# First chunk's keys by input tile, a tree of adds for the squares of x, and half of the values' low parts on VectorE

**Profile.** One profiled execution on the slowest core, in us unless ns is written; L12 is line 12 of the kernel. 1 busy time (PEld: TensorE's weight loads), 2 busy tenths in 40 slices (PEclk: granted clock), 3 DMA queues, 4 the chain that ended last, 5 costly groups with the idle time before them and its releaser, 6 DMA issues. The chain is left out here.

```text
span 598.1 us, 10949 instructions; the slowest of 8 cores (592.0 to 598.1 us)
## 1 busy us (share of the span) xinstructions
PE 571.2 (95%) x4254; PEld 544.4 (91%) x4254; DVE 366.9 (61%) x589; ACT 307.2 (51%) x499; POOL 274.6 (46%) x168
## 2 busy tenths in 40 slices
PE   6999999999999988988979999999999999999995
PEld 5799799899998987988979899999999999999995
DVE  2564865565814655778787977587555545554553
ACT  5826044045142623168947688587645455545432
POOL 3941030030007877247535464688655655565401
PEclk9999999999999998999979999999999999999997
DMA  8675442533565797999876990483955544554001
GB/s 230 199 209 180 150 165 109 170 125 128 150 239 157 191 230 175 211 283 210 195 170 147 241 261 2 150 286 113 328 192 207 209 140 180 213 192 160 2 1 71
DMA packets 50443, 104.22 MB, mean 174 GB/s; under 512 B 5404, under 2 KB 25532, under 8 KB 50236
## 3 DMA queue, kind: packets, MB, share of 16 engines
q1 hardware_dynamic: 50104, 103.26, 58.1%
q10 hardware_dynamic: 288, 0.27, 0.1%
HBM read 84.32 MB, written 19.19 MB: 173 GB/s over the span
## 5 line engine op out<-in xcount | busy, mean ns | idle before, releaser
L201 POOL TENSOR_TENSOR w_lo<-w_raw,w_hi 128x1024 fp32r<-128x1024 f32 (+1 forms) x72 | 174.0, 2428 | 131.8 <-ACT w_hi L194 123.7
L194 ACT ACTIVATE w_hi<-w_raw 128x1024 fp32r<-128x1024 f32 (+1 forms) x72 | 75.3, 1057 | 55.2 <-PE psum L86 46.1
L84 PE MATMUL psum<-h_hi,w_hi 128*128 128x258 f32 x352 | 100.1, 284 | 0.0
L86 PE MATMUL psum<-h_hi,w_lo 128*128 128x258 f32 x352 | 99.6, 283 | 0.0
L85 PE MATMUL psum<-h_lo,w_hi 128*128 128x258 f32 x352 | 99.2, 282 | 0.0
L1035 POOL TENSOR_TENSOR p_lo<-p_sb,p_hi 128x516 fp32r<-128x516 f32 x37 | 49.2, 1334 | 55.6 <-ACT p_hi L1176 55.2
L84 PE MATMUL psum<-w_hi,x_hi 128*128 128x260 f32 x256 | 73.1, 286 | 0.0
L86 PE MATMUL psum<-w_hi,x_lo 128*128 128x260 f32 x256 | 72.3, 283 | 0.0
L85 PE MATMUL psum<-w_lo,x_hi 128*128 128x260 f32 x256 | 72.0, 281 | 0.0
L85 PEld LDWEIGHTS psum<-h_lo,w_hi 128*128 128x128 f32 x352 | 66.8, 190 | 0.0
L84 PEld LDWEIGHTS psum<-h_hi,w_hi 128*128 128x128 f32 x352 | 66.6, 189 | 0.0
(11 more groups left out here) (197 smaller groups left out, 1559.9 us busy)
## 6 DMA issues: line engine op xcount, KB each, us to landing
w_raw<-in_w_up SPq DMA_DIRECT2D x44, 512.0 KB, 6.0
dn_raw<-in_w_down SPq DMA_DIRECT2D x22, 512.0 KB, 4.5
v_d<-v_st SPq DMA_DIRECT2D x16, 512.0 KB, 2.8
w_raw<-in_w_own SPq DMA_DIRECT2D x16, 512.0 KB, 7.2
v_h<-v_d SPq DMA_DIRECT2D x8, 1024.0 KB, 8.7
x_raw<-in_x_chunks SPq DMA_DIRECT2D x15, 512.0 KB, 6.8
k_hi_d<-k_hi SPq DMA_DIRECT2D x16, 256.0 KB, 2.3
k_lo_d<-k_lo SPq DMA_DIRECT2D x16, 256.0 KB, 3.3
```

What stands on the lines that cost most here:

```text
L84: nc.tensor.matmul(out, l_hi, r_hi, start=start and n == 0, stop=False)
L86: last = nc.tensor.matmul(out, l_lo, r_hi, start=False, stop=stop and n == len(parts) - 1)
L194: self.nc.scalar.activation(hi, raw, ACT.Copy).then_inc(self.hi_ready, 1)
L201: self.nc.gpsimd.tensor_tensor(lo, raw, hi.bitcast(F32), ALU.subtract).then_inc(self.split, 1)
```

**Timings so far.**

| | before |
|---|---|
| median of 3 runs | 603.08 us (600.86 to 605.54) |
| the profiled execution's own time | 599.93 us |
| its span, slowest core (all cores) | 598.1 us (592.0 to 598.1) |
| PE (TensorE matmul) busy | 571.2 us, 95% |
| DVE (VectorE) busy | 366.9 us, 61% |
| ACT (ScalarE) busy | 307.2 us, 51% |
| POOL (GpSimd) busy | 274.6 us, 46% |

**Computes.**

```python
h = rmsnorm(x, g_mix[l])
z = h @ w_in[l]                      # conv gates, q, k, v and the forget gates in one product
...
y_attn = fox_attention(q, k, v, log_f)
mix = concatenate([rmsnorm(y_conv, g_conv_out[l]), rmsnorm(y_attn, g_attn_out[l])], axis=-1)
x = x + mix @ w_o[l]
h = rmsnorm(x, g_ffn[l])
u = causal_dwconv(h @ w_up[l], w_ffn_conv[l])
a, g = u[..., :D_FF], u[..., D_FF:]
x = x + (silu(g) * a) @ w_down[l]
return rmsnorm(x, g_final)
```

**Modification.** The key weights of the chunks are laid out by rows of w_in (input tiles c) and not by key tiles, two rows to a slab, and are loaded, rounded and subtracted in that order. For the first chunk TensorE takes one input tile c after the other and adds its products to all four key tiles, in four PSUM banks; the row sum of squares stands between the products of the last c. The sum of the eight squared tiles is made by three adds in place, of 4, 2 and 1 tiles, in every chunk, and not by one reduction. VectorE makes the low parts of the first half of the value weights (two slabs) after the first sum, and GpSimd those of the second half, after that sum. In the last chunk the loads of the next weights wait for all eight slabs to be split.

```diff
     def keys(self, t):
-        cols = slice(t * C * P, (t + 1) * C * P)
-        return [w[:, cols].rearrange("p (c n) -> p c n", n=P) for w in (self.k_hi, self.k_lo)]
+        cols = slice(t * P, (t + 1) * P)
+        return [w[:, 0:C * KT * P].rearrange("p (c n) -> p c n", n=KT * P)[:, :, cols] for w in (self.k_hi, self.k_lo)]
+
+    def key_rows(self, s):
+        cols = slice(s * C * P, (s + 1) * C * P)
+        return [w[:, cols].rearrange("p (c n) -> p c n", n=KT * P) for w in (self.k_hi, self.k_lo)]
 
     def own_x(self):
         if s < K_SLABS:
-            return self.a["w_k"][s], raw, *self.keys(s)
+            raw = slot[:, 0:C * P].rearrange("p (c n) -> p c n", n=KT * P)
+            return self.a["w_k"][2 * s:2 * s + 2].rearrange("c p n -> p c n"), raw, *self.key_rows(s)
         if s < KV_SLABS:
             half, part = (s - K_SLABS) // 2, (s - K_SLABS) % 2
...
-            src, raw, _, _ = half_views(s, half)
-            sp.dma_start(raw, src).then_inc(slabs.loaded[s] if half else half_loaded[s], DMA)
-
-        def first_high(act, s, half):
-            _, raw, hi, _ = half_views(s, half)
-            act.wait_ge(slabs.loaded[s] if half else half_loaded[s], DMA)
+        def half_views(half):
+            return [t[:, half, :] for t in slabs.views(0)]
+
+        def load_first(sp, half):
+            src, raw, _, _ = half_views(half)
+            sp.dma_start(raw, src).then_inc(slabs.loaded[0] if half else half_loaded, DMA)
+
+        def first_high(act, half):
+            _, raw, hi, _ = half_views(half)
+            act.wait_ge(slabs.loaded[0] if half else half_loaded, DMA)
             nc.scalar.activation(hi, raw, ACT.Copy).then_inc(slabs.hi_ready if half else half_high, 1)
 
...
+
+        def value_low(eng, waits, s):
+            _, raw, hi, lo = slabs.views(s)
+            waits.wait_ge(slabs.hi_ready, s + 1)
+            return eng.tensor_tensor(lo, raw, hi.bitcast(F32), ALU.subtract)
 
         @block.sync
...
-            load_first(sp, 0, 0)
             for c in range(2):
+                load_first(sp, c)
                 sp.dma_start(x_raw[:, c, :], a["x_chunks"][0, 0][:, c, :]) \
                     .then_inc(x_loaded[0] if c else x_first_loaded, DMA)
-            load_first(sp, 1, 0)
-            load_x(0, 1)
-            load_first(sp, 0, 1)
-            load_x(0, 2)
-            load_first(sp, 1, 1)
-            load_x(0, 3)
-            for s in range(2, RAW):
+            for piece in range(1, 4):
+                slabs.load(sp, piece)
+                load_x(0, piece)
+            for s in range(K_SLABS, RAW):
                 slabs.load(sp, s)
             sp.wait_ge(consts_set, 1)
...
                 else:
+                    sp.wait_ge(slabs.split, KV_SLABS)
                     for s in range(KV_SLABS, KV_SLABS + RAW):
                         slabs.load(sp, s)
...
             for half in range(2):
-                for s in range(2):
-                    first_low(pool, s, half)
+                first_low(pool, half)
             pool.wait_ge(consts_set, 1)
             for t in (k["ident"], k["ident_bf"]):
...
+            for s in range(1, K_SLABS):
                 slabs.low(pool, s)
+            pool.wait_ge(ssum_ready, 1)
+            slabs.low(pool, KV_SLABS - 2)
+            pool.wait_ge(v_first_split, 2)
+            value_low(g, pool, KV_SLABS - 1).then_inc(slabs.split, 1 + V_SLABS // 2)
             for key in OUTS:
                 if key[0] not in "kq":
                     continue
...
-                for half in range(2):
-                    for t in range(2):
-                        pe.wait_ge(slabs.split if half else half_split, t + 1)
+                for c in range(C):
+                    pe.wait_ge(slabs.split if c else half_split, c // 2 + 1)
+                    pe.wait_ge(x_split, c + 1)
+                    for t in range(KT):
                         hi, lo = slabs.keys(t)
-                        for c in range(C // 2 * half, C // 2 * (half + 1)):
-                            pe.wait_ge(x_split, c + 1)
-                            end = split_product(nc, ring_bank(t), [(hi[:, c, :], lo[:, c, :], x_hi[:, 0, c, :],
-                                                                    x_lo[:, 0, c, :])], c == 0, c == C - 1)
-                        if half == 1:
+                        end = split_product(nc, ring_bank(t), [(hi[:, c, :], lo[:, c, :], x_hi[:, 0, c, :],
+                                                                x_lo[:, 0, c, :])], c == 0, c == C - 1)
+                        if c == C - 1:
                             end.then_inc(projected, 1)
+                        if c == C - 1 and t == KT // 2:
+                            sum_squares(0)
 
             def product(n, key):
                 if n >= RING and OUTS[n - RING][0] == "conv":
...
-                        if c == 0:
-                            pe.wait_ge(slabs.split, t + 1)
                         pe.wait_ge(x_split, C * j + c + 1)
                         end = split_product(nc, bank, [(hi[:, c, :], lo[:, c, :], x_hi[:, j % 2, c, :],
                                                         x_lo[:, j % 2, c, :])], c == 0, c == C - 1)
                 elif key[0] == "v":
                     _, j, t, half = key
-                    pe.wait_ge(slabs.split, K_SLABS + 2 * half + 2)
+                    pe.wait_ge(slabs.split if half else v_first_split, KV_SLABS if half else 2)
                     if j == CHUNKS - 1:
                         pe.wait_ge(x_split, C * (j + 1))
                     toks = slice(t * P, (t + 1) * P)
...
-                if n >= 2:
+                if n >= KT:
                     product(n, key)
                 j, i = n // PER_CHUNK, n % PER_CHUNK
-                if j < CHUNKS and i == (KT - 1 if j == 0 else 1):
+                if 1 <= j < CHUNKS and i == 1:
                     sum_squares(j)
                 if key == ("k", CHUNKS - 1, 1):
                     pe.wait_ge(consts_built, 1)
...
-            first_high(act, 0, 0)
-            act.wait_ge(gain_loaded, DMA)
             for c in range(C):
+                if c < 2:
+                    first_high(act, c)
+                elif c % 2 == 0:
+                    slabs.high(act, c // 2)
+                if c == 0:
+                    act.wait_ge(gain_loaded, DMA)
                 x_high(0, c)
-                if c == 1:
-                    first_high(act, 1, 0)
-                elif c >= C // 2 - 1 and c % 2 == 1 and c < C - 1:
-                    first_high(act, c // 2 - 1, 1)
-            for s in range(2, K_SLABS):
-                slabs.high(act, s)
             act.wait_ge(consts_set, 1)
             x_square(0, 0)
...
                     dve.wait_ge(row_summed, j)
-                v.tensor_reduce(ssum[:, :], x_raw[:, :, :].rearrange("p c t -> p t c"), AX.X,
-                                ALU.add).then_inc(ssum_ready, 1)
+                for n, half in enumerate((C // 2, C // 4)):
+                    v.tensor_tensor(x_raw[:, 0:half, :], x_raw[:, 0:half, :], x_raw[:, half:2 * half, :],
+                                    ALU.add).then_inc(x_added, 1)
+                    dve.wait_ge(x_added, 2 * j + n + 1)
+                v.tensor_tensor(ssum[:, :], x_raw[:, 0, :], x_raw[:, 1, :], ALU.add).then_inc(ssum_ready, 1)
 
             def reciprocals(j):
                 dve.wait_ge(rms_ready, j + 1)
...
+            for s in range(K_SLABS, K_SLABS + V_SLABS // 2):
+                value_low(v, dve, s).then_inc(v_first_split, 1)
             dve.wait_ge(vectors_loaded, 4 * DMA)
             for n, key in enumerate(OUTS):
...
         "b_f": np.ascontiguousarray(np.asarray(b_f)[0]),
-        "w_k": column_tiles(w_in, [k0 + P * n for n in range(KT)]),
+        "w_k": np.ascontiguousarray(w_in[:, k0:k0 + ATTN].reshape(C, P, ATTN)),
         "w_v": np.concatenate([column_tiles(w, [0], VC) for w in values]),
         "w_own": column_tiles(w_in, own_starts),
```

More of the change, by code:

```diff
@@ L302, in project @@
         consts_built = m.sem("consts_built")
-        half_loaded = m.sems("w_half_loaded", 2)
+        half_loaded = m.sem("w_half_loaded")
         half_high = m.sem("w_half_high")
@@ L312, in project @@
         x_squared = m.sem("x_squared")
+        x_added = m.sem("x_squares_added")
+        v_first_split = m.sem("v_first_split")
         ssum_ready = m.sem("ssum_ready")
@@ L350, in ring_bank, with first_low @@
             return psum[:, n % RING, :]
-        def half_views(s, half):
-            return [t[:, C // 2 * half:C // 2 * (half + 1), :] for t in slabs.views(s)]
-        def load_first(sp, s, half):
-            src, raw, _, _ = half_views(s, half)
-            sp.dma_start(raw, src).then_inc(slabs.loaded[s] if half else half_loaded[s], DMA)
-        def first_high(act, s, half):
-            _, raw, hi, _ = half_views(s, half)
-            act.wait_ge(slabs.loaded[s] if half else half_loaded[s], DMA)
+        def half_views(half):
[6 more added lines that the diff above has]
```

(17 more changed lines are left out.)

**Outcome.** The edit saved 0.52% of the run time.

| | before | after |
|---|---|---|
| median of 19 executions | 603.14 us | 598.93 us |
| ratio of after to before, 95% interval | | 0.9948 (0.9931 to 0.9965) |
| span of the profiled execution, slowest core (all cores) | 598.1 us (592.0 to 598.1) | 597.2 us (588.8 to 597.2) |
| mean span of the eight cores | 595.6 us | 593.2 us |
| TensorE busy | 571.2 us | 571.3 us |

The two medians hold every execution and are 4.2 us apart; the ratio leaves out those in which the cores of one die ran disturbed, and of 603.1 us it is 3.1 us less (2.1 to 4.2). TensorE has as much to do as before, so what was won are its stops. The kernel after is told by its slowest core, core 5, unless another is named; the rows of before were core 7.

A forecast was written before the change was run, and what follows sets the result against it. TensorE was taken to bound the kernel, so only its stops could be won: 0.8 + 0.3 + 1.3, about 2.4 us less, giving 600.7 us, with a range of 597.5 to 604.0.

The forecast's parts named there:

- TensorE bounds the kernel, so only its stops can be won.: Whole kernel: TensorE is busy 571 of 598 us, so only stops in the two places the change touches can be won.
- The order by input tile wins 0.8 us of waits and 0.3 us of gaps.: First chunk, between first products: the 1.8 us stop falls to 1 us, gaining 0.8 us, and 0.3 us from smaller gaps.
- VectorE's two value lows cost 1.4 us each and fit before the first value product at about 31 us.: First chunk: VectorE makes two low parts of value weights, 1.4 us each, before the first value product at about 31 us.
- The wait for the second sum, 1.3 us, goes away, as the adds take 4.8 us.: Second chunk's sum of squares: adds take about 4.8 us against 7.40 us by reduction, removing TensorE's whole 1.3 us wait.
- The chunks after it show none to win.: Chunks after the second: no wait for the sum of squares there to win, so no gain counted.
- The way to the other side: Half-length weight pieces land late, VectorE and GpSimd slow each other at 27 to 32 us: some 4 us net loss, 605 us.

**Why the prediction was right in size and wrong in two of its terms.**

The forecast was 2.4 us less, 600.7 us; measured were 3.1 us less by the ratio (2.1 to 4.2), with a median of 598.9 us. **The main cause is that the sum of squares of the second chunk is ready before TensorE asks for it.** Before, TensorE waited for it in front of the second row sum 1.18 us on the mean of eight cores, up to 2.2 us, and by the starts of the matmuls the stop cost 1.35 us (1.58 us from the start of the matmul ahead to that of the row sum, where 0.23 us is the spacing without a stop). After, no core waits there. With the adds alone put into the kernel before, the wait was gone on all eight cores and the kernel took 0.9952 of the time (0.9923 to 0.9981). With the reduction kept in chunks 1 to 3 and only the first chunk as in after, the wait was gone as well but for 0.23 us on one core (0.9960, 0.9930 to 0.9989), there because the sum starts 2.6 us earlier. Either way does it; the gains of the two parts therefore don't add. The second cause is fewer waits between the first products, of which less reached the later stages.

Point by point:

- *TensorE bounds the kernel, so only its stops can be won.* Right: its busy time is 571.2 us before and 571.3 us after, and the start of the fourth row sum moved by 2.57 us, the mean span by 2.5 us.
- *The order by input tile wins 0.8 us of waits and 0.3 us of gaps.* Right in size for the waits: between the first products TensorE waited 1.83 us on the mean before, 0.50 us after. It is not chance: the two kernels with the old order had 1.83 and 1.95 us, the four with the new one 0.43 to 1.17 us. But of these 1.3 us only 0.36 us arrive at the first value product, for the next reason, and because in the profiled execution of after the first product started 0.65 us later (8.14 us against 7.49). That start is hardly the change's doing: three more kernels with the same first loads had it at 7.00 to 7.48 us. It also goes with short waits: after's four cores that started at 8.48 to 9.40 us waited 0.2 us at most, the one that started at 6.77 waited 2.3 us. Start and waits taken together fell by 0.7 us from before to after (9.32 to 8.64 us), and by 1.4 us from the mean of the two kernels with the old order to that of the four with the new one. The 0.3 us of smaller gaps was not measured by itself.
- *VectorE's two value lows cost 1.4 us each and fit before the first value product at about 31 us.* This step failed. They took 2.3 us each and ended near 33 us, and on four of eight cores the first value product waited 0.75 to 0.89 us for them (0.42 us on the mean). The price came from a row of another operation, with one operand in PSUM, during which GpSimd stood still; here it subtracts at the same time. With GpSimd's subtraction put behind them the two took 2.38 us. The product itself starts at 33.4 us, and not at 31, a time that I had taken too early; at 31 the wait would have been some 2 us.
- *The wait for the second sum, 1.3 us, goes away, as the adds take 4.8 us.* Right: the adds took 4.3 us, the wait is gone.
- *"The chunks after it show none to win."* This step failed by half a microsecond. Up to the third row sum the kernel gained 0.30 us more, most of it on one core: after a stop of 2.2 us TensorE's clock fell there to its lower level (granted 0.66 from 70 to 75 us, and starts 0.43 us apart where they are 0.23), and that core took 1.8 us longer to the third row sum than after's. And in front of the fourth row sum, every core had a gap too small for the list of waits: on the slowest core the sum was ready at 154.95 us (147.40 + 7.55), the last matmul ahead of it started at 154.66 and the row sum at 155.00, where the next matmul in line comes after 0.12 us (VectorE and TensorE of before, core 7):

```profile
147.40 7.55 DVE L674 TENSOR_REDUCE ssum<-x_raw 128x512 f32<-128x4096 f32 x1
...
154.66 0.28 PE L86 MATMUL psum<-w_hi,x_lo 128*128 128x260 f32 x1
```

  With the adds the row sum starts 0.12 us after the matmul ahead of it, and that is 0.23 us more.
- *The way to the other side: pieces half as long land late, and VectorE and GpSimd slow each other.* The second half came true, at a tenth of the price that I gave it (0.42 us of 4). The first half didn't: the pieces of 2 KB moved at 346 GB/s between 8 and 16 us, more than the 289 GB/s of before, and no core waited in the first chunk for a low part of the key weights.

The sum as measured at the fourth row sum: 0.36 us at the first value product (1.3 us fewer waits, less 0.42 us of new wait and 0.65 us of a late first product, and small gaps), 1.68 us up to the second row sum (1.35 us of it the stop; the other 0.33 us is a delay right behind the first row sum, where two starts are 0.52 us apart and not 0.12, and which now lies ahead of the first value product), 0.30 us and 0.23 us after it: 2.57 us. So the stop forecast at 1.3 us was right, and the new order forecast at 1.1 us was worth 0.7 us here by start and waits together; one cost of 0.4 us and two gains of 0.5 us together were missing. That the sum still came out at 2.4 us against 2.57 is in part luck, as these errors nearly cancelled.

That the parts of this change were made together has a reason that I hadn't seen. The adds and GpSimd's subtractions disturb each other: with the adds alone in the kernel before, the first sum took 8.5 us where it was 7.7 by reduction. And the new order with the reduction kept made the kernel slower, by 0.27% (0.08 to 0.47%), as TensorE waited 1.35 us for the first sum and 2.67 us for the value lows behind it. In the change, GpSimd starts its value lows only after the first sum is done, and VectorE has the time to make the first half.

**What to carry to other kernels.**

When an engine is busy for 95% of the span, look for its few stops, on every core, and count each from matmul start to matmul start, since a stop can cost more than its listed wait (here 1.35 us for 1.18). A stop at a hand-over goes as well by an earlier start of the helper as by a shorter helper, so gains of changes that do both are not added. Before an elementwise operation of two SBUF operands goes to VectorE, look at what GpSimd does in that stretch: the price of the same operation from a stretch where GpSimd is idle can be half of the true one (here 1.19 us against 2.3).

**What the runs showed of the hardware.**

**Two engines, one subtraction at a time.** Subtractions of 1040 columns of float32 take VectorE 1.19 us (2.38 for two) and GpSimd 2.42 us. Started 0.17 us apart, VectorE's two ended after 4.60 us and GpSimd's one after 3.34 us. These are near the times of strict turns: VectorE from 28.42 to 29.61 us, GpSimd then to 32.03 (measured 31.93), VectorE then to 33.22 (measured 33.02). The reduction, which has one operand, took 7.73 us beside GpSimd's subtractions and 7.50 us without. The Trainium skill, "SBUF — State Buffer", section "Who interferes with whom", states a rule of this kind: an instruction of VectorE with two SBUF inputs and one of GpSimd that reads SBUF exclude each other, and a reduction never contends. The traces here agree with it, with 3% between 7.50 and 7.73 us left over.

**The reduction across tiles cost more per element than the adds.** It reads 4096 columns with a stride of 512 and took 7.40 to 7.56 us, 1.8 ns for each; the adds write 3584 columns in 4.3 us, 1.2 ns for each.

**TensorE's clock after a short pause.** Timeline of TensorE, after, core 5:

```profile
9.09 0.77 PE L84 MATMUL psum<-x_hi,wk_hi 128*128 128x512 f32 x1 [2.47 <-DVE x_lo L677]
...
13.07 0.63 PE L84 MATMUL psum<-x_hi,wk_hi 128*128 128x512 f32 x1
13.50 0.63 PE L85 MATMUL psum<-x_lo,wk_hi 128*128 128x512 f32 x1
13.93 0.56 PE L86 MATMUL psum<-x_hi,wk_lo 128*128 128x512 f32 x1
14.32 0.39 PE L84 MATMUL psum<-x_hi,wk_hi 128*128 128x512 f32 x1
14.55 0.40 PE L85 MATMUL psum<-x_lo,wk_hi 128*128 128x512 f32 x1
```

From 9.7 to 14.3 us the starts are 0.43 us apart, then 0.23: 512 columns at 1.2 GHz and near 2.4 GHz. TensorE had stood still for 2.47 us before it. That is why the stretch from 8 to 16 us holds 20 matmuls on this core, and by 12 starts that are 0.2 us too long it cost the core some 2.4 us. The granted clock reads 1.00 for the stretch, so the lower level is concluded here from the spacing alone; after the stop of 2.2 us at 70 us in before, spacing and granted clock (0.66) agree. The Trainium skill, "TensorE: Matmul & The Clock Gate", section "Wait — 56ns, not 53.3ns?", gives 426.7 ns between starts of 512 columns at the lower clock; the rows agree. Whether it happens is not told by the pause alone: of after's cores, core 0 stood still for 2.17 us and had starts 0.23 us apart at once, while core 6 stood still for 0.57 us and had eight matmuls at the slow spacing. Summed over the cores of the profiled executions there were about 45 matmuls at that spacing both before and after, so the change neither gained nor lost by it in the first chunk; the other four kernels had 6 to 38. At 0.2 us each that moves a single core by over 2 us, and the mean of eight cores by up to 1 us.
